# h1 transposed by 128x1024 DMA transposes on the SP queue in place of TensorE transposes, x of block 1 in the residual buffers, df folds in the pooled pass

**Profile.** The page is one execution under the profiler, slowest core; times in us unless marked ns, Lnnn a source line. Parts: engine busy times, 40 slices in busy tenths (PEclk is TensorE's granted clock), DMA queues, the critical chain, the costliest instruction groups (busy, mean ns, idle before and its releaser), DMA issues. The chain is left out here.

```text
span 3829.4 us, 56940 instructions; the slowest of 8 cores (3800.1 to 3829.4 us)
## 1 busy us (share of the span) xinstructions
PE 3629.5 (95%) x18952; PEld 1767.9 (46%) x18952; DVE 1948.4 (51%) x3896; ACT 1246.5 (33%) x2723; POOL 214.4 (6%) x308
## 2 busy tenths in 40 slices
PE   6979999999999999999998586899999999999997
PEld 2434444444444444444444285344444444444443
DVE  2435455645565556555646374344454544444444
ACT  3223333433343334333432164123322222222222
POOL 0000100010001000000000200000000000000000
PEclk9989999999999999999999898999999999999999
DMA  9796867786778677767765495655444445544441
GB/s 204 148 208 196 237 227 218 223 236 216 233 215 242 215 234 211 239 209 229 214 209 187 139 280 196 208 179 174 166 166 164 165 154 178 184 167 154 154 165 56
DMA packets 521435, 746.65 MB, mean 195 GB/s; under 512 B 15808, under 2 KB 426048, under 8 KB 513856
## 3 DMA queue, kind: packets, MB, share of 16 engines
q1 hardware_dynamic: 472912, 589.01, 48.8%
q0 software_dynamic: 48240, 154.00, 14.8%
HBM read 643.16 MB, written 153.09 MB: 208 GB/s over the span
## 5 line engine op out<-in xcount | busy, mean ns | idle before, releaser
L428 PE MATMUL bk<-s_hT,s_ring 128*128 128x512 bf16 x5760 | 1257.3, 380 | 28.9 <-DMA s_ring<-wb_in 25.2
L428 PEld LDWEIGHTS bk<-s_hT,s_ring 128*128 128x128 bf16 x5760 | 562.9, 98 | 710.5 <-issue 40.3
L1272 PE MATMUL bk<-s_h,s_ringb 128*128 128x512 bf16 x3072 | 676.3, 381 | 19.8 <-DMA s_ringb<-wb_in 13.6
L1272 PEld LDWEIGHTS bk<-s_h,s_ringb 128*128 128x128 bf16 x3072 | 299.9, 98 | 386.8 <-issue 36.1
L456 PE MATMUL bk<-s_ring,s_YG 128*128 128x512 bf16 x1920 | 419.9, 381 | 4.2 <-DMA s_ring<-w_out 4.2
L456 PEld LDWEIGHTS bk<-s_ring,s_YG 128*128 128x128 bf16 x1920 | 188.0, 98 | 229.8 <-issue 8.5
L817 DVE TENSOR_TENSOR s_xr<-bk,s_xr 128x512 f32<-128x512 f32 x128 | 88.1, 692 | 364.5 <-PE bk L456 349.1
L1429 DVE TENSOR_TENSOR s_xq<-bk,s_xq 128x512 f32<-128x512 f32 x128 | 88.6, 692 | 335.4 <-PE bk L1317 335.4
L1269 PE MATMUL bk<-s_ringb,s_h 128*128 128x512 bf16 x1024 | 225.4, 381 | 28.0 <-DMA s_ringb<-wb_in 28.0
L556 ACT ACTIVATE s_YG<-bk 128x512 bf16<-128x512 f32 x256 | 152.9, 597 | 297.1 <-PE bk L428 297.1
L1317 PE MATMUL bk<-s_Wo,s_GZ 128*128 128x512 bf16 x1024 | 241.9, 379 | 0.0
(11 more groups left out here) (140 smaller groups left out, 3772.0 us busy)
## 6 DMA issues: line engine op xcount, KB each, us to landing
s_ring<-wb_in SPq DMA_DIRECT2D x200, 1024.0 KB
s_ringb<-wb_in SPq DMA_DIRECT2D x128, 1024.0 KB, 7.2
s_ring<-wb_out SPq DMA_DIRECT2D x60, 1024.0 KB
s_xr<-x SPq DMA_DIRECT2D x64, 512.0 KB, 9.6
X<-s_xr POOLq DMA_DIRECT2D x64, 512.0 KB, 6.5
s_xq<-X SPq DMA_DIRECT2D x64, 512.0 KB, 10.0
y<-s_xq POOLq DMA_DIRECT2D x64, 512.0 KB, 5.7
s_xn<-x SPq DMA_DIRECT2D x15, 2048.0 KB, 16.2
```

What stands on the lines that cost most here:

```text
L428: ins = e.matmul(out=bank(*key)[:], lhsT=sv[:, k, ec * 128:(ec + 1) * 128], rhs=h[:, k, :], start=(k == 0), stop=(k == 7))
L1272: ins = e.matmul(out=bank(*key)[:], lhsT=sv[:, k, m * 128:(m + 1) * 128], rhs=h[:, k, :], start=(k == 0), stop=(k == 7))
```

**Timings so far.**

| | us |
|---|---|
| median of 3 runs | 3906.28 |
| lowest, highest | 3840.45, 4033.92 |
| profiled execution, its own time | 3831.01 |
| its span, slowest core (fastest core) | 3829.4 (3800.1) |
| TensorE busy | 3629.5 (95%) |
| VectorE busy | 1948.4 (51%) |
| ScalarE busy | 1246.5 (33%) |
| HBM traffic over the span | 208 GB/s |

**Reference program.**

```python
def even_layer(x, g, w_in, conv_w, pool_w, pool_scale, w_out):
    h = rmsnorm(x, g)
    p = jnp.einsum('bsd,de->bse', h, w_in)
    a_h, a_b, a_c, a_z, b_v, b_z = jnp.split(p, EVEN_SPLITS, axis=-1)
    y_a = short_conv_mixer(a_h, a_b, a_c, conv_w) * jax.nn.silu(a_z)
    y_b = multiscale_pool_mixer(b_v, pool_w, pool_scale) * jax.nn.silu(b_z)
    y = jnp.concatenate([y_a, y_b], axis=-1)
    return x + jnp.einsum('bse,ed->bsd', y, w_out)

def odd_layer(x, g, w_in, sgu_norm_g, sgu_ws, sgu_bs, fnet_w, w_out):
    h = rmsnorm(x, g)
    p = jnp.einsum('bsd,de->bse', h, w_in)
    c_u, c_v, c_z, d_f, d_z = jnp.split(p, ODD_SPLITS, axis=-1)
    y_c = chunked_sgu(c_u, c_v, sgu_norm_g, sgu_ws, sgu_bs) * jax.nn.silu(c_z)
    y_d = fourier_mixer(d_f, fnet_w) * jax.nn.silu(d_z)
    y = jnp.concatenate([y_c, y_d], axis=-1)
    return x + jnp.einsum('bse,ed->bsd', y, w_out)
```

**Change tried.**

- h1 goes to four buffers of its own, `hb1`. The SP queue issues a transposing DMA for each, from `hb1[r]` (128x1024 bf16) into `h1T`, after the first three slab loads of the block; TensorE's transposes of h1 and ScalarE's copies are gone. TensorE waits for the transposes just ahead of `df`, and the store of `h1T` waits for them too. The transposes wait for `df` of the block before and for that store of the block before.
- x of block 1 is loaded early into the residual buffers `xr` rather than into `xn` after the norm of block 0.
- Both `fd` folds move ahead: each comes behind the `bv` projections of its half, and its weights have room in `YG`.
- The output projection of block 0 now goes through the contraction index in the outer loop over eight banks, as that of the last block did, and the output slabs of these two blocks come free quarter by quarter (`out_q`).

```diff
+            hb1 = [sbt(ph, "hb1_%d" % i, [128, D], BF16) for i in range(4)]
...
             wbv_lo = Ve[0][:].rearrange("p a b -> p (a b)")[:, 0:4096].rearrange("p (m d) -> p m d", m=4)
-            wfold_hi = HF[:, 4096:8192].rearrange("p (m d) -> p m d", m=4)
+            wbv_hi = HF[:, 4096:8192].rearrange("p (m d) -> p m d", m=4)
+            wdf_lo = YG[1][:].rearrange("p a b -> p (a b)")[:, 4096:8192].rearrange("p (m d) -> p m d", m=4)
+            wdf_hi = YG[0][:].rearrange("p a b -> p (a b)")[:, 4096:8192].rearrange("p (m d) -> p m d", m=4)
 
             row_in = sem("l0_row_in")
@@ -240,19 +246,17 @@
                     order.extend(("fb", c, k) for k in range(8))
                 order.extend(tiles_of(kind, 0, c))
                 in_group(1, kind, c)
-            order.extend(("fd", 6, k) for k in range(8))
-            loads.append(("fd", 0, 6, None))
+                if kind == "bv":
+                    order.extend(("fd", c - 2, k) for k in range(8))
+                    loads.append(("fd", 0, c - 2, None))
             order.extend(("t", 2, r) for r in range(4))
             order.extend(("out", 0, m) for m in range(8))
-            loads.extend(("out", 0, q, ("out", 0, 7)) for q in range(4))
-            order.extend(("fd", 7, k) for k in range(8))
-            loads.append(("fd", 0, 7, None))
+            loads.extend(("out", 0, q, ("outq", 0, q) if q < 3 else ("out", 0, 7)) for q in range(4))
             NW0 = len(loads)
             for i in range(2, NU + 2):
                 if i < NU:
                     for kind, c in PART1:
                         in_group(i, kind, c)
-                order.extend(("t1", i - 2, r) for r in range(4))
                 if i < NU:
                     for kind, c in PART2:
...
                 if i <= NU:
                     order.extend(("out", i - 1, m) for m in range(8))
-                    loads.extend(("out", i - 1, q, ("out", i - 1, 7)) for q in range(4))
+                    loads.extend(("out", i - 1, q, ("outq", 1, q) if i == NU and q < 3 else ("out", i - 1, 7)) for q in range(4))
                 if i == NU:
                     df_group(i - 2)
...
-                        e.wait_ge(*full(*loads[w - NRING][3]))
+                    last = loads[w - NRING][3]
+                    if last is not None and last[0] == "outq":
+                        e.wait_ge(out_q, 3 * last[1] + last[2] + 1)
+                    elif last is not None:
+                        e.wait_ge(*full(*last))
                     if w - NRING < NW0:
                         e.wait_ge(*slot_saved(w - NRING))
...
+                    for r in range(4):
+                        e.dma_start(out=xr[r][:], in_=x_d[512 + r * 128:512 + (r + 1) * 128, :]).then_inc(x1_in, 16)
                     for dst, src in ((convw, convw_d), (pscale, pscale_d), (invt, inv_d), (beta, beta_d), (idx, idx_d),
                                      (g1r, g1_d.partition_broadcast(128))):
                         e.dma_start(out=dst[:], in_=src).then_inc(const_in, 16)
 
                     def load_x(i):
-                        e.wait_ge(h_done, 4 * i)
+                        e.wait_ge(h_done, 4 if i == 2 else 4 * i)
                         e.dma_start(out=xn[:], in_=x_d[i * 512:(i + 1) * 512, :].rearrange("(r p) d -> p r d", p=128)
                                     ).then_inc(x_in, 16)
 
                     def load_xr(j):
                         for r in range(4):
                             t = j * 512 + r * 128
-                            if j:
+                            if j == 0:
+                                e.wait_ge(h_done, 8)
+                            else:
                                 e.wait_ge(h1_done, 4 * (j - 1) + r + 1)
                                 e.wait_ge(x1_out[r], 16 * j)
@@ -363,11 +374,8 @@
                             s = wb_out0[c * 512:(c + 1) * 512, :].rearrange("(k p) d -> p k d", p=128)
                         e.dma_start(out=o, in_=s).then_inc(ring_loaded[b], 16)
 
-                    load_x(1)
-                    save_w(0)
-                    save_w(1)
                     load_x(2)
-                    for w in range(2, 8):
+                    for w in range(8):
                         save_w(w)
                     load_xr(0)
                     for w in range(8, NW0):
@@ -377,7 +385,14 @@
                         if i + 1 < NU:
                             load_x(i + 1)
                         n_in = (12 if i < NU else 0) + 2 + (4 if i <= NU else 0)
-                        for _ in range(n_in):
+                        for n in range(n_in):
+                            if n == min(3, n_in - 1):
+                                if i >= 3:
+                                    e.wait_ge(*full("df", i - 3, 7))
+                                    e.wait_ge(ht_out, 16 * (i - 2))
+                                for r in range(4):
+                                    e.wait_ge(h1_done, 4 * (i - 2) + r + 1)
+                                    e.dma_start_transpose(out=h1T[:, :, r * 128:(r + 1) * 128], in_=hb1[r][:]).then_inc(h1T_in, 16)
                             load_w(w)
                             w += 1
                         if i <= NU:
@@ -457,7 +472,7 @@
                                                rhs=sv[:, ek % 4, hf * 512:(hf + 1) * 512], start=(ek == 0), stop=(ek == 15))
                             ins.then_inc(*fill("out", j, m))
 
-                    def out_last(j):
+                    def out_by_k(j):
                         Y = YG[j % 2]
                         for m in range(8):
...
@@ -475,6 +490,8 @@
                                                rhs=sv[:, ek % 4, hf * 512:(hf + 1) * 512], start=(ek == 0), stop=(ek == 15))
                                 if ek == 15:
                                     ins.then_inc(*fill("out", j, m))
+                            if ek % 4 == 3 and ek < 15:
+                                ins.then_inc(out_q, 1)
 
                     e.wait_ge(const_cast, 1)
                     transposes("t", 0, h_done)
@@ -490,28 +507,27 @@
                             e.wait_ge(wfold_in[c - 8], 16)
                             if c == 8:
                                 e.wait_ge(poolw_in, 16)
-                            fold("fb", c, (wbv_lo, wfold_hi)[c - 8], lambda m: pwv[:, m // 2, m % 2, :])
+                            fold("fb", c, (wbv_lo, wbv_hi)[c - 8], lambda m: pwv[:, m // 2, m % 2, :])
                         inproj(0, kind, c)
                         inproj(1, kind, c)
-                    e.wait_ge(dc_in, 16)
-                    e.wait_ge(wfold_in[2], 16)
-                    fold("fd", 6, wfold_hi, lambda m: dcv[:, m % 2, :])
+                        if kind == "bv":
+                            e.wait_ge(wfold_in[c - 6], 16)
+                            if c == 8:
+                                e.wait_ge(dc_in, 16)
+                            fold("fd", c - 2, (wdf_lo, wdf_hi)[c - 8], lambda m: dcv[:, m % 2, :])
                     transposes("t", 2, h_done)
-                    out(0)
-                    e.wait_ge(wfold_in[3], 16)
-                    fold("fd", 7, wfold_hi, lambda m: dcv[:, m % 2, :])
+                    out_by_k(0)
                     for i in range(2, NU + 2):
                         if i < NU:
                             transposed("t", i)
                             for kind, c in PART1:
                                 inproj(i, kind, c)
-                        transposes("t1", i - 2, h1_done)
                         if i < NU:
                             for kind, c in PART2:
                                 inproj(i, kind, c)
                         if i == NU:
-                            out_last(NU - 1)
-                        transposed("t1", i - 2)
+                            out_by_k(NU - 1)
+                        e.wait_ge(h1T_in, 16 * 4 * (i - 1))
                         df(i - 2)
                         if i < NU:
                             for kind, c in PART3:
@@ -523,15 +539,17 @@
                 @block.scalar
                 def _(e):
                     def squares(i):
-                        if i:
-                            e.wait_ge(x_in, 16 * i)
+                        if i == 1:
+                            e.wait_ge(x1_in, 64)
+                        elif i:
+                            e.wait_ge(x_in, 16 * (i - 1))
                         e.wait_ge(ss_zero, i + 1)
                         for r in range(4):
                             if i == 0:
                                 e.wait_ge(x0_in[r], 16)
                             if sqc.n:
                                 e.wait_ge(*sqc.now())
-                            e.activation(out=junk[:], in_=xn[:, r, :], func=AF.Square, accum_out=ss[0][:, r:r + 1]
+                            e.activation(out=junk[:], in_=xr[r][:] if i == 1 else xn[:, r, :], func=AF.Square, accum_out=ss[0][:, r:r + 1]
```

(51 more changed lines are left out.)

**Effect.** Slower: a run takes 1.4% more time than it did.

| | before | after |
|---|---|---|
| median of 4 runs, us | 3873.49 | 3893.39 |
| lowest, highest | 3840.45, 4033.92 | 3885.91, 3915.13 |
| span of the profiled execution, slowest core | 3829.4 | 3892.0 |
| fastest core | 3800.1 | 3827.6 |

The ratio after to before is 1.0141 (95% interval 1.0089 to 1.0192): the change made the kernel 1.4% slower.

What follows compares the result with a forecast made beforehand. It took TensorE to bound the first layer and summed 27 + 30 + 5 - 14 = 48 us off the lowest earlier run, 3840 us. Shaded towards the risk, it expected 3802 us, range 3750 to 3900.

Steps and rivals of the forecast that it cites:

- TensorE's gain: First-layer blocks: dropping 32 TensorE transposes of h1 saves 1.95 us in each of 14 blocks, 27 us.
- The start: Start of the kernel: TensorE's idle waits shrink as x, folds and output slabs move, 7 + 3 + 20 = 30 us.
- The step on x of block 1: Start: x in buffers of its own removes TensorE's 7.49 us idle for the norm of block 1, counted 7 us.
- The folds and the output slabs: Start: output slabs freed by quarters gain 3 us of 4.23; folds in the pooled pass 20 of 21.75.
- The end: Last output projection no longer idles 8.69 us for h1 but waits for pooling on VectorE; 5 us gained.
- The price on the DMA side: After the output projection: fourth slab, behind norm and transposes, lands just when wanted; 1 us a block, 14 us lost.
- The slow transposes: Transposes hold DMA engines or SP queue 5 us each; slabs 10 us late, 140 us lost; over 2% slower, chance 0.20.

**Why the prediction was wrong.**

The prediction forecast 3802 us, 1% faster than the 3840 us of the lowest run before: 27 us gained by TensorE in the blocks, 30 at the start, 5 at the end, less 14 us for the DMA side. The change made the kernel 1.4% slower.

**The main cause.** Each block's fifth weight slab, the first of df, comes late. It is released late, because the transposes and their wait for the norm stand ahead of it in the SP queue (13.6 us after the block's start, where the kernel before issued it 3.7 us after). And then it shares the DMA engines with the store of h1T and the cast pieces (later phases' weights, which the GpSimd queue casts from f32 to bf16, three pieces right behind the store in blocks 3 to 10), which follow it by 2.4 us. On the slowest core df starts 4.5 to 7.7 us late in the blocks with three casts, and its first matmuls run at 1.2 GHz (in block 7 the granted clock is 0.50 in the 4 us about its start). Either repair takes away df's wait for its slab and turns the loss into a gain: with the transposes behind the fifth slab the kernel took 0.9911 of the time before, with the store and casts held until df had begun 0.9934, against 1.0141 for the change as it is.

**Neither half does it alone.** With TensorE transposes and the SP queue held 11.7 us for the norm, the ratio was 0.9913, no loss; df wanted the slab 29.5 us after the block's start and the store came 7.2 us behind the release. With the hold 2.4 us longer it was 0.9994. With h1 transposed by DMAs of an eighth of the size at the old place, which release the slab as late but bring store and df earlier, it was 1.0069, and with whole ones 1.0141: three steps of 0.7 to 0.8% each, every one with an interval of some 0.3%. The last of the steps is the engine time of the transposes. The slab has a margin of a few microseconds, and the change uses it up from three sides: a release 2 us later than the wait for the norm alone gives (13.6 us against 11.7), a df that starts 1.95 us sooner since TensorE's transposes are gone, and a store that starts 3 us sooner since the DMA's result needs no copy by ScalarE.

**TensorE's gain, 27 us predicted.** Right for the work, 1.95 us a block. With the transposes issued behind the fifth slab instead of the third, core 0 does a block without waits in 126.1 us, against 127.9 us in the same core of the kernel before. But even there the four slower cores, which set the kernel's time, took 128.3 to 129.0 us a block: what TensorE saved went into waits for slabs.

**The start, 30 us predicted.** Right in the main, a little less: block 2 starts 24.4 us earlier (264.27 us against 288.64, slowest core to slowest core). The wait of 21.75 us for its first slab is gone. The step on x of block 1, 7 us predicted, was wrong: the wait of 7.49 us fell to 6.36 us only, the projections behind it took 16.89 us in place of 13.97 us, and the next ones start at 75.5 us in both kernels, so the early load bought nothing. The folds and the output slabs, 3 + 20 us predicted, bought the 24.4 us. With TensorE transposes and the rest of the change kept, the kernel took 0.9931 of the time before.

**The end, 5 us predicted.** From df of block 15 to the next phase it took 8.5 us less. As predicted, the last output projection no longer waits for h1 (8.69 us before) but for the pooling on VectorE (9.9 us in five pieces).

**The price on the DMA side, 14 us predicted.** This is the term that failed, and with it the sign. It was 8.6 us a block, 112 us over 13 blocks: they took 87.1 us longer, and TensorE had 25.4 us less to do in them. The prediction followed the fourth slab and put its arrival near 9 us behind the norm, at the rate of a plain copy. In block 7 of the slowest core that slab did come so, about 9 us behind the norm, and in time; in most other blocks of this core slabs ahead of df were late too, by 0.6 to 5.0 us in sum. The prediction left out the fifth slab behind it, and did not ask what else the earlier h1T would set off: the store waits only for h1T, and the casts stand behind the store. Nor did it count the slow clock after the gap ahead of df, 1.8 us in block 7.

**The slow transposes, the way out that it named.** It gave 5 us for each and 140 us in all, near 3920 us. The measured 3893 us came near that, but not by that mechanism: the four issues took 5.67 us in all in block 7, and a transpose landed 3.6 us (median) after its issue. In engine time, the SP queue held the 16 engines for 2042 us on the mean of the cores, against 1873 us with TensorE transposes, and 1909 us with these and the queue held for the norm: 2.1 to 2.6 us for each of 64. With plain copies of the same bytes it was 1950 us, 0.6 to 1.2 us each; a transpose of 256 KB so takes two to three times the engines of a copy. Cutting the transposes to an eighth at their place gave back 0.7% of the 2.1% that the transposing DMAs cost. The Trainium skill, page "Advanced Engine Details and Errata", section "X-Bar Transpose (TRN2)", says that transpose DMAs are as fast as regular ones; the engine time here does not agree, and the measurement decides.

The store goes out from the GpSimd queue and the slab from the SP queue, and still the store's and casts' delay alone cleared df of its waits. The Trainium skill, page "DMA: Bandwidth & Descriptors", section "Issuing engines are not separate DMA queues", says that DMAs of all issuing engines run on the same 16 DMA engines and interleave; the trace agrees, with the engines 97% busy while the slab was late.

**What stays open.** Store and casts were moved together. With TensorE transposes and the longer hold, df of core 0 waits 0.8 to 5.1 us for slabs in each block with three casts and not at all in blocks 11 to 15, which points to the casts; but it waits 1.9 us in block 2, which has none, and no run separated them. In the changed kernel the blocks without casts don't show it, since the fourth slab is late there in place of the fifth. Why the cores fall into two groups of four was not tried either. They are some 35 us apart with the transposes behind the fifth slab, and some 40 us with TensorE transposes and the longer hold, so whole transposes are not needed for it; with the transposes behind the fifth slab cut to an eighth all cores lie within 20 us (3755 to 3775 us), in the kernel before within 29 us.

**What to carry to other kernels.**

When a tensor's making is moved to the DMA queue, look at three things besides its own cost: which transfers now stand behind its wait in the same queue, what its earlier arrival releases on other queues, and by how much the consumer now comes sooner. Refill every free buffer before a queue is made to wait. Where the DMA engines are nearly full, as here (97% busy while the slab was late), follow each transfer that is wanted in the next stretch to its deadline, not only the first behind the change.

**What was not expected of the hardware.**

- A transposing DMA of 128x1024 bf16 made 1056 packets, a plain copy of the same bytes in rows of 2 KB 144 packets, and it held the engines two to three times as long (2.1 to 2.6 us against 0.6 to 1.2 us, by the run without either that is taken off).
- A 1 MB slab took 6.9 us to land and the next, issued 0.6 us behind it, 18.7 us, with the store of 1 MB and three casts issued 2 to 4 us later.
- With a gap of 5.24 us before df the granted clock was down to 0.50; the next 64 matmuls took 15.77 us for 13.98 us.
- Issuing the four transposes took 5.67 us in the one place, where the norm's quarters come 1.2 us apart, and 12 to 16 us behind five slabs.
